# Copying transposed probabilities bank by bank, and finishing the left half of the output first

## The chip, the cores and the metric

The kernel runs on the 8 cores of one Trainium2 chip, all with the same program. Each core computes 128 of the 1024 output rows and reads all of the input; no data passes between the cores. The metric is the device time in microseconds of the slowest core; the time of a kernel is the median of its runs.

## The reference

One hybrid layer, cut to what matters here:

```python
xn = rms_norm(x, norm_pre_g)
h, b_gate, c_gate, z_conv, q, k, v, z_attn, q_idx, k_idx, w_idx = split(xn @ w_in)
y_conv = b_gate * conv3_causal(c_gate * h) * silu(z_conv)
# indexer: each query keeps its top 256 admissible keys
score = sum_h w_idx[h] * relu(q_idx[h] . k_idx)
p = softmax(where(selected, q . k / 8, -inf))      # 8 heads of 64
y_attn = (p @ v) * silu(z_attn)
y = concat([y_conv, y_attn]) @ w_out               # 1024 x 1024
return x + rms_norm(y, norm_post_g)
```

All data are float32, with SEQ = D_MODEL = 1024.

## The kernel before

**Precision.** A float32 operand of a matmul is split into a rounded part (`fp32r`, "hi") and the rest ("lo"); a product takes three matmuls (`three`, L545): hi x hi, lo x hi and hi x lo. A weight unit of 128x1024 is loaded by SyncE, rounded by ScalarE (`round_unit`, L816), and its rest is formed by GpSimd (`split_unit`, L473). TensorE waits for the rest before it uses the unit.

**Order.** The engines run in parallel and wait for each other by semaphores. Behind the selection of keys, the order of each engine's work is written out by hand in lists (L95 to L108). In `PE_STEPS` a step is

- W b.j: unit j of the block b of own projections (4: the gate of the convolution, 5: its other gate) for the core's own rows, in bank 7;
- S i: the scores of heads 2i and 2i+1;
- T a: eight transposes of head a's probabilities `Pr` into banks 2 and 3, four into each (L767);
- O a: eight matmuls of the values with head a's transposed probabilities `PT` into bank 4 (L780), for odd heads with a transpose of the attention gate `ga` behind them;
- Y: four transposes of the convolution's gate `gz`;
- F k: output unit k (k = 0 to 7, loaded units 32 to 39), accumulated into bank 0 (left half of the columns) and bank 1 (right half), three matmuls each.

In `ACT_STEPS`, h n rounds unit n, e a is the exponential of head a, t a copies and rounds the transposed probabilities to `PT` (L956), o a copies part of bank 4 to `other`, g a scales a head's gate, and ta and tc are tanh. In `DVE_STEPS`, m a masks the scores and finds the maximum (L1196), p a subtracts what t a rounded (the rest, L1206), r a is a reciprocal, o a sums a head's output and, for odd heads, makes `yTh` and `yTl` of a pair, ga, gz and gb make gates, and yq makes the convolution's four blocks of `yTh` and `yTl`. T a of head a waits until p of the head before it has read both banks; O a waits until p a is done.

**The end.** ScalarE squares bank 0 and then bank 1 with a sum over the row (L974); VectorE adds the two sums, multiplies each bank by the gain, takes the reciprocal of ScalarE's square root, scales each half, adds the residual, and two DMAs write the halves.

Of the kernel before, what the change touches and what calls it, by code (L numbers as in the profile page):

```python
# [17 lines left out]
F32 = mybir.dt.float32  # L18
# [6 lines left out]
ALU = mybir.AluOpType  # L25
ACT = mybir.ActivationFunctionType
# [4 lines left out]
P = 128  # L31
SEQ, DM = 1024, 1024
TILES = SEQ // P
KB = DM // P
HALF = 512
CHUNK = 64
TOPK = 256
HEADS, HD = 8, 64
# [12 lines left out]
EPS = 1e-6  # L51
# [18 lines left out]
OUT_UNITS = tuple(range(32, 40))  # L70
# [23 lines left out]


PE_STEPS = steps("""W1.0 W1.1 W1.2 W1.3 W2.0 W2.1 W2.2 W2.3 S0 W3.0 W3.1 S1 T0 W3.2 W3.3 T1 O0 W4.0 W4.1 S2 T2 O1 W4.2 W4.3 T3 O2
W5.0 W5.1 S3 W5.2 T4 W5.3 O3 T5 Y O4 F0 F1 T6 O5 F2 T7 F3 O6 F4 O7 F5 F6 F7""")

# [24 lines left out]
def build(nc, t_in, out):  # L125
# [16 lines left out]
    with ctx:  # L142
# [21 lines left out]
        bias, _, o_high = place("bias", [P, SEQ], BF16, o_rbc)  # L164
# [34 lines left out]
        eps, zero = small("eps", 1), small("zero", 1)  # L199
# [4 lines left out]
        sso, stdo, rstdo = small("sso", 4), small("stdo", 1), small("rstdo", 1)  # L204
# [28 lines left out]
        PT, o_PT, e = place("PT", [P, 2, TILES, 2, P], F32R, e)  # L233
# [11 lines left out]
        yTh, _, e = place("yTh", [P, KB, P], F32R, e)  # L245
# [76 lines left out]
        def unit_lo(n):  # L322
            a = place_of(n)
            return wlo[:, a, :] if a < RING else more_lo[a - RING][:]

        def unit_hi(n):
            a = place_of(n)
            return whi[:, a, :] if a < RING else more_hi[a - RING][:]
# [7 lines left out]
        def unit_is_split(n):  # L336

            return S["w_lo"], sum(1 for m in range(n + 1) if m not in CONV_UNITS)
# [203 lines left out]
        def _(pe):  # L542
            mm = nc.tensor.matmul

            def three(acc, lh, ll, rh, rl_, first, last):  # L545
                mm(acc, lh, rh, start=first, stop=False)  # L546
                mm(acc, lh, rl_, start=False, stop=False)  # L547
                return mm(acc, ll, rh, start=False, stop=last)  # L548
# [172 lines left out]
            for kind, *at in PE_STEPS:  # L721
                a = at[0] if at else None
                if kind == "W":
                    j = at[1]
                    if a == H_BLOCK and j == 0:
                        pe.wait_ge(S["v_lo"], 4)
                        pe.wait_ge(S["xg_ready"], 1)
                    if a == C_BLOCK and j == 0:
                        pe.wait_ge(S["v_lo"], TILES)
                    if a == ZA_BLOCK and j == 0:  # L730
                        pe.wait_ge(S["u_ready"], 1)
                        pe.wait_ge(S["xo_loaded"], 32)
                    if a == ZC_BLOCK and j == 0:
                        pe.wait_ge(S["gated"], 1)
                    if a == B_BLOCK and j == 0:
                        pe.wait_ge(S["gated"], 2)
                    if a in CONV_BANK:
                        conv_unit(a, j)
                    else:
                        own_unit(a, j, 7)  # L740
                if kind == "S":

                    if a == 0:
                        pe.wait_ge(S["qT_lo"], 1)
                        pe.wait_ge(S["h_ready"], 1)
                    pe.wait_ge(S["k_lo"], a + 1)
                    if a >= 1:
                        pe.wait_ge(S["s_masked"], 2 * a)
                    if a == 1:
                        pe.wait_ge(S["u_ready"], 1)  # L750
                    for n in range(2):
                        cols = slice(n * HALF, (n + 1) * HALF)
                        for q, k, first, last in ((QTh, KH, True, False), (QTh, KL, False, False), (QTl, KH, False, True)):
                            for half in range(2):
                                r = HD * half
                                i = mm(pb[s_bank(2 * a + half) + n], q[r:r + HD, a, :], k[r:r + HD, a, cols], start=first, stop=last)  # L756
                    i.then_inc(S["s_psum"], 2)
                if kind == "T":
                    pe.wait_ge(S["p_ready"], a + 1)
                    if a == 0:  # L760
                        pe.wait_ge(S["s_masked"], 2)
                    for hf in range(2):
                        if a >= 1:
                            pe.wait_ge(S["t_lo"], a)
                        for jj in range(4):
                            j = 4 * hf + jj
                            i = nc.tensor.transpose(pb[2 + hf][:, jj * P:(jj + 1) * P], Pr[:, a % 3, j * P:(j + 1) * P], ident[:])  # L767
                        i.then_inc(S["t_psum"], 1)
                if kind == "O":
                    pe.wait_ge(S["t_lo"], a + 1)  # L770
                    if a % 2:
                        pe.wait_ge(S["o_summed"], a)
                    elif a:
                        pe.wait_ge(S["ya_lo"], a // 2)
                    else:
                        pe.wait_ge(S["u_ready"], 1)
                        pe.wait_ge(S["v_lo"], TILES)

                    for j in range(TILES):
                        i = mm(pb[4][:, 0:2 * P], VP[:, j, a, :, :].rearrange("p s d -> p (s d)"),  # L780
                               PT[:, a % 2, j, :, :].rearrange("p s r -> p (s r)"), start=(j == 0), stop=(j == TILES - 1))
                    if a % 2:

                        pe.wait_ge(S["ga_scaled"], a + 1)
                        i = nc.tensor.transpose(pb[4][:, 2 * P:3 * P], ga[:, (a // 2) * P:(a // 2 + 1) * P], ident[:])
                    i.then_inc(S["o_psum"], 1)
                if kind == "Y":
                    pe.wait_ge(S["gated"], 3)
                    for b in range(CB):
                        i = nc.tensor.transpose(pb[7][:, b * P:(b + 1) * P], gz[:, b * P:(b + 1) * P], ident[:])  # L790
                    i.then_inc(S["gzT_psum"], 1)
                if kind == "F":
                    n = OUT_UNITS[a]
                    if a == 0:
                        pe.wait_ge(S["s_masked"], HEADS - 1)
                    pe.wait_ge(S["yc_lo"] if a < 4 else S["ya_lo"], a // 2 + 1 if a < 4 else a - 3)
                    pe.wait_ge(*unit_is_split(n))
                    for hf in range(2):
                        cols = slice(hf * HALF, (hf + 1) * HALF)
                        i = three(pb[hf], yTh[:, a, :], yTl[:, a, :], unit_hi(n)[:, cols], unit_lo(n)[:, cols], a == 0, a == KB - 1)  # L800
                        if a == KB - 1:
                            i.then_inc(S["out_psum"], 1)
                    if a < KB - 1:
                        i.then_inc(S["out_unit"], 1)

        @block.scalar
        def _(act):
# [128 lines left out]
            for kind, *at in ACT_STEPS:  # L936
# [15 lines left out]
                if kind == "t":  # L952
                    if a >= 2:
                        act.wait_ge(S["o_psum"], a - 1)
                    act.wait_ge(S["t_psum"], 2 * a + 2)
                    A(PT[:, a % 2, :, 0, :], banks[:, 2:4, :].rearrange("p b (j s) -> p (b j) s", s=P), ACT.Copy).then_inc(S["t_hi"], 1)  # L956
                if kind == "o":

                    act.wait_ge(S["o_psum"], a + 1)
# [7 lines left out]
                    act.wait_ge(S["p_inv"], 2 * a + 2)  # L967
                    A(ga[:, mine], ga[:, mine], ACT.Copy, scale=rinv[:, a:a + 1]).then_inc(S["ga_scaled"], 1)
            nc.scalar.preload_act_table(ACT.Sqrt)
            act.wait_ge(S["t_lo"], HEADS)  # L970
            act.wait_ge(S["ya_lo"], PAIRS)
            for n in range(2):
                act.wait_ge(S["out_psum"], n + 1)
                A(sqo[:, n * HALF:(n + 1) * HALF], pb[n], ACT.Square, accum_out=sso[:, n:n + 1]).then_inc(S["out_sq"], 1)  # L974
            act.wait_ge(S["out_step"], 1)
            A(stdo[:], sso[:, 2:3], ACT.Sqrt, bias=eps[:], scale=1.0 / DM).then_inc(S["out_std"], 1)
            act.wait_ge(S["out_ready"], 2)
            nc.scalar.dma_start(out[:, HALF:DM], oS[:, HALF:DM]).then_inc(S["stored"], 16)

# [1 line left out]
        def _(dve):  # L981
# [189 lines left out]
            for kind, *at in DVE_STEPS:  # L1171
# [30 lines left out]
                    dve.wait_ge(S["p_inv"], 2 * a + 1)  # L1202
                    V.tensor_scalar(rinv[:, a:a + 1], rinv[:, a:a + 1], half_rstd[:], None, ALU.mult).then_inc(S["p_inv"], 1)
                if kind == "p":
                    dve.wait_ge(S["t_hi"], a + 1)
                    V.tensor_tensor(PT[:, a % 2, :, 1, :], banks[:, 2:4, :].rearrange("p b (j s) -> p (b j) s", s=P),  # L1206
                                    PT[:, a % 2, :, 0, :].bitcast(F32), ALU.subtract).then_inc(S["t_lo"], 1)
                if kind == "o":

                    rows = slice(HD * (a % 2), HD * (a % 2) + HD)  # L1210
# [40 lines left out]
            for n in range(2):  # L1251
                cols = slice(n * HALF, (n + 1) * HALF)
                dve.wait_ge(S["out_sq"], n + 1)
                if n == 1:
                    V.tensor_tensor(sso[:, 2:3], sso[:, 0:1], sso[:, 1:2], ALU.add).then_inc(S["out_step"], 1)
                V.tensor_tensor(oS[:, cols], pb[n], gP[:, cols], ALU.mult).then_inc(S["out_scaled"], 1)
            dve.wait_ge(S["out_std"], 1)
            V.reciprocal(rstdo[:], stdo[:]).then_inc(S["out_step"], 1)
# [60 lines left out]
```

## Time and profile before

| what | value |
|---|---|
| median of 3 runs | 200.81 us (199.91 to 201.74) |
| the profiled execution's own time | 200.74 us |
| its span on the slowest core (core 0) | 198.9 us |
| spans of the other cores | 196.4 to 198.3 us |
| TensorE busy | 182.9 us, 92% of the span |
| VectorE, ScalarE, GpSimd busy | 66%, 63%, 61% |

A span goes from the first to the last instruction of a core. The profile of one execution stands for all; its rows give the start of an instruction in us from the span's start, its duration, engine (PE is TensorE, PEld its weight loads, DVE VectorE, ACT ScalarE, POOL GpSimd), line, operation, output and inputs, shape and count. A mark at the end gives the idle time of the engine ahead of the row, and what ended it.

### The profile page before, as it was taken

What the parts mean: (1) busy time and instruction counts of PE and PEld (TensorE: products, weight loads), DVE (VectorE), ACT (ScalarE), POOL (GpSimd) and SP (SyncE); (2) the same over time, 40 slices, a digit from 0 to 9 for tenths busy, and PEclk for the clock granted to TensorE, in tenths of its full rate; (3) what the DMA queues carried; (4) which work ended last, traced back from release to release, by engine and by line L of the source; (5) the groups of instructions that cost most, each with busy time, mean ns of one, the idle gap of its engine ahead of it and who ended that gap; (6) DMA issues with size and microseconds to landing.
All of it is one profiled execution on the core that took longest, in us unless ns stands there. A gap on an engine that the chain in (4) does not pass through costs nothing.

```text
span 198.9 us, 2796 instructions; the slowest of 8 cores (196.4 to 198.9 us)
## 1 busy us (share of the span) xinstructions
PE 182.9 (92%) x952; PEld 151.5 (76%) x952; DVE 130.4 (66%) x321; ACT 124.9 (63%) x211; POOL 121.9 (61%) x67
## 2 busy tenths in 40 slices
PE   6699999969899999999999999997999789889980
PEld 6378888857688888888888889996787577768860
DVE  0444810169947875998699999897584754794434
ACT  3476767887545736445576677662689787966550
POOL 1034000032197698793920899997999989996910
PEclk9879999999999999999999999999999999999997
DMA  4899999993827684965237179844866256383002
GB/s 105 218 333 330 340 331 332 308 311 77 233 35 210 170 227 100 306 95 129 116 54 189 79 229 318 278 141 128 289 210 216 99 213 189 143 301 109 0 0 105
DMA packets 13726, 37.77 MB, mean 190 GB/s; under 512 B 2176, under 2 KB 4608, under 8 KB 13712
## 3 DMA queue, kind: packets, MB, share of 16 engines
q1 hardware_dynamic: 13568, 37.34, 61.1%
q10 hardware_dynamic: 144, 0.26, 0.3%
q8 instruction: 7, 0.11, 0.2%
q14 instruction: 7, 0.06, 0.1%
HBM read 34.38 MB, written 0.52 MB: 175 GB/s over the span
## 4 chain that ended last, share of the span: by engine, by line
PE 58%; DVE 11%; DMA 11%; SPq 9%; issue 5%; ACT 4%; DVEq 0%; ACTq 0%
PE banks L546 14%; PE banks L548 14%; PE banks L547 14%; DMA iqraw<-w_iq 11%; PE banks L621 7%; SPq L391 4%; PE banks L756 3%; PE banks L780 2%; PE banks L767 2%; SPq L373 2%; DVE Pr L1196 2%; ACT PT L956 2%; PE banks L647 1%; DVE Kf L1018 1%; PE banks L648 1%
## 5 line engine op out<-in xcount | busy, mean ns | idle before, releaser
L473 POOL TENSOR_TENSOR wlo<-wraw,whi 128x1024 fp32r<-128x1024 f32 x25 | 59.4, 2401 | 18.5 <-ACT whi L816 9.0
L816 ACT ACTIVATE whi<-wraw 128x1024 fp32r<-128x1024 f32 x23 | 23.8, 1053 | 7.6 <-DMA wraw<-units 7.4
L546 PE MATMUL banks<-whi,xh 128*128 128x512 f32 x72 | 28.2, 392 | 0.0
L548 PE MATMUL banks<-whi,xl 128*128 128x512 f32 x72 | 28.1, 390 | 0.0
L547 PE MATMUL banks<-wlo,xh 128*128 128x512 f32 x72 | 28.0, 389 | 0.0
L546 PE MATMUL banks<-xh,whi 128*128 128x512 f32 x64 | 25.8, 403 | 0.1
L547 PE MATMUL banks<-xl,whi 128*128 128x512 f32 x64 | 25.4, 397 | 0.0
L548 PE MATMUL banks<-xh,wlo 128*128 128x512 f32 x64 | 25.4, 397 | 0.0
L913 ACT ACTIVATE junk_high<-key,cand 128x512 bf16<-128x512 int16 x16 | 11.5, 721 | 10.3 <-DVE cand L1149 10.3
L913 ACT ACTIVATE junk_low<-key,cand 128x512 bf16<-128x512 f32 x16 | 11.6, 722 | 9.0 <-DVE cand L1149 7.5
L494 POOL TENSOR_SCALAR KH<-Kf 128x1024 fp32r<-128x1024 f32 x4 | 11.1, 2774 | 9.1 <-DMA Kf<-rotG 9.1
L548 PEld LDWEIGHTS banks<-whi,xl 128*128 128x128 f32 x72 | 13.5, 188 | 2.8
L547 PEld LDWEIGHTS banks<-wlo,xh 128*128 128x128 f32 x72 | 13.5, 188 | 2.8
L546 PEld LDWEIGHTS banks<-whi,xh 128*128 128x128 f32 x72 | 13.5, 188 | 2.7
L500 POOL TENSOR_TENSOR wlo<-wraw,whi 128x512 fp32r<-128x512 f32 x1 | 1.4, 1352 | 23.1 <-ACT whi L813 23.1
L546 PEld LDWEIGHTS banks<-xh,whi 128*128 128x128 f32 x64 | 12.4, 194 | 3.6 <-DVE wlo L1000 0.8
L1196 DVE CUSTOM_DVE_ANT_0 Pr<-banks,bias 128x1024 f32<-128x1024 f32 x8 | 9.7, 1222 | 8.3 <-PE banks L756 7.0
L1206 DVE TENSOR_TENSOR PT<-banks,PT 128x1024 fp32r<-128x1024 f32 x8 | 9.8, 1224 | 7.0 <-ACT PT L956 7.0
L548 PEld LDWEIGHTS banks<-xh,wlo 128*128 128x128 f32 x64 | 12.3, 192 | 2.7
L547 PEld LDWEIGHTS banks<-xl,whi 128*128 128x128 f32 x64 | 12.3, 192 | 2.5
L990 DVE SCALAR_TENSOR_TENSOR xl<-xraw,gp,xh 128x1024 fp32r<-128x1024 f32 (+1 forms) x8 | 9.3, 1169 | 6.7 <-ACT xh L844 5.1
L473 POOL TENSOR_TENSOR more_lo<-more_raw,more_hi 128x1024 fp32r<-128x1024 f32 x5 | 12.8, 2578 | 0.0
(205 smaller groups left out, 444.7 us busy)
## 6 DMA issues: line engine op xcount, KB each, us to landing
wraw<-units SPq DMA_DIRECT2D x30, 512.0 KB, 4.5
rows<-x_rows SPq DMA_DIRECT2D x8, 512.0 KB, 18.8
xraw<-xT SPq DMA_DIRECT2D x7, 512.0 KB, 11.8
more_raw<-units SPq DMA_DIRECT2D x5, 512.0 KB, 4.2
whi_raw<-units SPq DMA_DIRECT2D x4, 512.0 KB, 6.0
iqraw<-w_iq SPq DMA_DIRECT2D x2, 520.0 KB, 20.5
adm<-admit SPq DMA_DIRECT2D x2, 512.0 KB, 5.6
xg<-own_T SPq DMA_DIRECT2D x1, 520.0 KB, 7.0
```

The costliest lines, as they stand in the source:

```text
L391: sp.dma_start(rows[t][:], t_in["x_rows"][t * P:(t + 1) * P, :]).then_inc(row_loaded[t], 16)
L473: g.tensor_tensor(unit_lo(n), unit_raw(n), unit_hi(n).bitcast(F32), ALU.subtract).then_inc(S["w_lo"], 1)
L494: g.tensor_scalar(KH[:, b, :], Kf[:, b, :], 1.0, None, ALU.mult).then_inc(S["k_hi"], 1)
L546: mm(acc, lh, rh, start=first, stop=False)
L547: mm(acc, lh, rl_, start=False, stop=False)
L548: return mm(acc, ll, rh, start=False, stop=last)
L621: i = mm(pb[CONV_BANK[b] + cb][:, 0:OWN], unit_raw(n)[:, cols], xg[:, k, :], start=(k == 0), stop=(k == KB - 1))
L816: A(unit_hi(n), unit_raw(n), ACT.Copy).then_inc(S["v_w_hi"] if n in V_UNITS else S["w_hi"], 1)
L913: A(junk_of(step)[:, HALF:SEQ], src, ACT.Sign, scale=-1.0, bias=cand[:], accum_out=below[:]).then_inc(S["below_ready"], 1)
L990: return V.scalar_tensor_tensor(xl[:, k, cols], raw, gp[:, k:k + 1], xh[:, k, cols].bitcast(F32), ALU.mult, ALU.subtract)
L1196: V.tensor_tensor_reduce(Pr[:, a % 3, :], banks[:, b0:b0 + 2, :].rearrange("p b s -> p (b s)"), bias[:], -SCALE, BIG, ALU.add, ALU.min, nm ...
L1206: V.tensor_tensor(PT[:, a % 2, :, 1, :], banks[:, 2:4, :].rearrange("p b (j s) -> p (b j) s", s=P), PT[:, a % 2, :, 0, :].bitcast(F32), AL ...
```

## The change

Two edits. The copies t a and the subtractions p a of a head are made per bank: two instructions of 128x512 for one of 128x1024, each with its own wait; so the semaphores `t_hi` and `t_lo` count two per head, T a waits per bank, and O a waits for the first half ahead of its first matmul and for the second ahead of its fifth. And F6 and F7 are replaced by G0 and G1: G0 multiplies units 6 and 7 for the left half, G1 for the right half. With the second edit goes a smaller one at the end: VectorE no longer adds the two sums of squares; it makes the first one, scaled and with epsilon, the bias of ScalarE's square root, whose input is the second one.

```diff
-W5.0 W5.1 S3 W5.2 T4 W5.3 O3 T5 Y O4 F0 F1 T6 O5 F2 T7 F3 O6 F4 O7 F5 F6 F7""")
+W5.0 W5.1 S3 W5.2 T4 W5.3 O3 T5 Y O4 F0 F1 T6 O5 F2 T7 F3 O6 F4 O7 F5 G0 G1""")
...
                     for hf in range(2):
                         if a >= 1:
-                            pe.wait_ge(S["t_lo"], a)
+                            pe.wait_ge(S["t_lo"], 2 * a - 1 + hf)
...
                 if kind == "O":
-                    pe.wait_ge(S["t_lo"], a + 1)
+                    pe.wait_ge(S["t_lo"], 2 * a + 1)
...
                     for j in range(TILES):
+                        if j == TILES // 2:
+                            pe.wait_ge(S["t_lo"], 2 * a + 2)
...
+                if kind == "G":
+
+                    cols = slice(a * HALF, (a + 1) * HALF)
+                    for k in (KB - 2, KB - 1):
+                        pe.wait_ge(S["ya_lo"], k - 3)
+                        pe.wait_ge(*unit_is_split(OUT_UNITS[k]))
+                        hi, lo = unit_hi(OUT_UNITS[k]), unit_lo(OUT_UNITS[k])
+                        i = three(pb[a], yTh[:, k, :], yTl[:, k, :], hi[:, cols], lo[:, cols], False, k == KB - 1)
+                    i.then_inc(S["out_psum"], 1)
...
-                    act.wait_ge(S["t_psum"], 2 * a + 2)
-                    A(PT[:, a % 2, :, 0, :], banks[:, 2:4, :].rearrange("p b (j s) -> p (b j) s", s=P), ACT.Copy).then_inc(S["t_hi"], 1)
+                    for hf in range(2):
+                        act.wait_ge(S["t_psum"], 2 * a + hf + 1)
+                        A(PT[:, a % 2, 4 * hf:4 * hf + 4, 0, :], pb[2 + hf].rearrange("p (j s) -> p j s", s=P), ACT.Copy).then_inc(S["t_hi"], 1)
...
             act.wait_ge(S["out_step"], 1)
-            A(stdo[:], sso[:, 2:3], ACT.Sqrt, bias=eps[:], scale=1.0 / DM).then_inc(S["out_std"], 1)
+            act.wait_ge(S["out_sq"], 2)
+            A(stdo[:], sso[:, 1:2], ACT.Sqrt, bias=sso[:, 2:3], scale=1.0 / DM).then_inc(S["out_std"], 1)
...
-                    dve.wait_ge(S["t_hi"], a + 1)
-                    V.tensor_tensor(PT[:, a % 2, :, 1, :], banks[:, 2:4, :].rearrange("p b (j s) -> p (b j) s", s=P),
-                                    PT[:, a % 2, :, 0, :].bitcast(F32), ALU.subtract).then_inc(S["t_lo"], 1)
+                    for hf in range(2):
+                        part = slice(4 * hf, 4 * hf + 4)
+                        dve.wait_ge(S["t_hi"], 2 * a + hf + 1)
+                        V.tensor_tensor(PT[:, a % 2, part, 1, :], pb[2 + hf].rearrange("p (j s) -> p j s", s=P),
+                                        PT[:, a % 2, part, 0, :].bitcast(F32), ALU.subtract).then_inc(S["t_lo"], 1)
...
-                if n == 1:
-                    V.tensor_tensor(sso[:, 2:3], sso[:, 0:1], sso[:, 1:2], ALU.add).then_inc(S["out_step"], 1)
+                if n == 0:
+                    V.tensor_scalar(sso[:, 2:3], sso[:, 0:1], 1.0 / DM, EPS, ALU.mult, ALU.add).then_inc(S["out_step"], 1)
```

The step F keeps its two halves for k = 0 to 5 and signals `out_unit` behind each of them.

## Rows read from the trace of the kernel before

**Rows 1.** Timeline of TensorE, core 0: pauses in front of W4.3, W5.0, T5, O4, F0.

```profile
158.82 0.50 PE L546 MATMUL banks<-more_hi,xo 128*128 128x512 f32 x1 [0.68 <-POOL more_lo L473]
...
162.82 0.50 PE L546 MATMUL banks<-whi,xo 128*128 128x512 f32 x1 [0.52 <-DVE gz L1184]
...
172.93 1.06 PE L767 MATMUL banks<-ident,Pr 128*128 128x128 f32 x8 [0.57 <-DVE PT L1206]
...
174.95 1.19 PE L780 MATMUL banks<-PT,VP 128*128 128x256 f32 x8 [0.52 <-DVE yTl L1222]
176.54 0.47 PE L546 MATMUL banks<-whi,yTh 128*128 128x512 f32 x1 [0.41 <-issue]
```

**Rows 2.** Timelines of the three engines at the end, 190 to 195 us.

```profile
190.42 0.29 DVE L1222 TENSOR_TENSOR yTl<-banks,yTh 128x128 fp32r<-128x128 f32 x1
...
190.86 0.39 PE L546 MATMUL banks<-whi,yTh 128*128 128x512 f32 x1
...
192.02 0.40 PE L548 MATMUL banks<-whi,yTl 128*128 128x512 f32 x1
...
192.54 0.60 ACT L974 ACTIVATE sqo<-banks 128x512 f32<-128x512 f32 x1 [2.01 <-PE banks L548]
...
193.15 0.60 ACT L974 ACTIVATE sqo<-banks 128x512 f32<-128x512 f32 x1
...
193.97 0.15 DVE L1255 TENSOR_TENSOR sso<-sso 128x1 f32<-128x1 f32 x1
194.03 0.68 DVE L1256 TENSOR_TENSOR oS<-banks,gP 128x512 f32<-128x512 f32 x1
```

**Rows 3.** Timelines of ScalarE, VectorE and TensorE from t2 to `gz`, 154 to 163 us.

```profile
154.95 1.02 ACT L956 ACTIVATE PT<-banks 128x1024 fp32r<-128x1024 f32 x1 [1.20 <-PE banks L767]
156.00 0.27 ACT L962 ACTIVATE other<-banks 64x128 f32<-64x128 f32 x1
...
160.09 1.15 ACT L951 ACTIVATE Pr<-Pr,nmax 128x1024 f32<-128x1024 f32 x1 [1.49 <-DVE nmax L1196]
...
161.36 0.69 ACT L948 ACTIVATE tz<-banks,half_rstd 128x512 f32<-128x512 f32 x1
...
156.01 1.23 DVE L1206 TENSOR_TENSOR PT<-banks,PT 128x1024 fp32r<-128x1024 f32 x1 [0.90 <-ACT PT L956]
...
158.83 1.21 DVE L1196 CUSTOM_DVE_ANT_0 Pr<-banks,bias 128x1024 f32<-128x1024 f32 x1
...
162.08 0.69 DVE L1184 SCALAR_TENSOR_TENSOR gz<-tz,banks 128x512 f32<-128x512 f32 x1 [2.03 <-ACT tz L948]
...
160.09 0.40 PE L548 MATMUL banks<-more_hi,xo 128*128 128x512 f32 x1
...
161.12 1.19 PE L780 MATMUL banks<-PT,VP 128*128 128x256 f32 x8
```

**Rows 4.** Timelines of ScalarE at t6 and of TensorE at T7.

```profile
180.53 1.03 ACT L956 ACTIVATE PT<-banks 128x1024 fp32r<-128x1024 f32 x1 [2.90 <-PE banks L767]
...
182.51 0.39 PE L548 MATMUL banks<-more_hi,yTl 128*128 128x512 f32 x1
182.97 1.06 PE L767 MATMUL banks<-ident,Pr 128*128 128x128 f32 x8
```

**Rows 5.** Timelines of ScalarE and VectorE at t4, p4 and gb.

```profile
170.50 1.03 ACT L956 ACTIVATE PT<-banks 128x1024 fp32r<-128x1024 f32 x1
...
171.56 1.23 DVE L1206 TENSOR_TENSOR PT<-banks,PT 128x1024 fp32r<-128x1024 f32 x1 [0.26 <-ACT PT L956]
172.70 0.74 DVE L1188 SCALAR_TENSOR_TENSOR gz<-banks,half_rstd,gz 128x512 f32<-128x512 f32 x1
```

**Rows 6.** Timelines of GpSimd (units 28 and 29, 30 to 32) and TensorE at W5.2.

```profile
158.72 4.75 POOL L473 TENSOR_TENSOR wlo<-wraw,whi 128x1024 fp32r<-128x1024 f32 x2
164.52 7.11 POOL L473 TENSOR_TENSOR wlo<-wraw,whi 128x1024 fp32r<-128x1024 f32 x3 [1.05 <-ACT whi L816]
...
167.37 0.51 PE L546 MATMUL banks<-whi,xo 128*128 128x512 f32 x1
```

More of the change, by code:

```diff
@@ L799, in _ @@
                         cols = slice(hf * HALF, (hf + 1) * HALF)
[L800 to L804, printed above, removed]
+                        i = three(pb[hf], yTh[:, a, :], yTl[:, a, :], unit_hi(n)[:, cols], unit_lo(n)[:, cols], a == 0, False)
+                    i.then_inc(S["out_unit"], 1)
         @block.scalar
@@ L969, in _ @@
             nc.scalar.preload_act_table(ACT.Sqrt)
-            act.wait_ge(S["t_lo"], HEADS)
+            act.wait_ge(S["t_lo"], 2 * HEADS)
             act.wait_ge(S["ya_lo"], PAIRS)
```

## Prediction

> **What bounds the kernel now.** I read the page's busy shares first (TensorE far ahead of the rest), then the granted clock by stage (full through the attention stage and the output projection), and then TensorE's timeline from the first attention head to the last output unit, looking only for the marked pauses. All times are those of core 0, the slowest. TensorE pauses in front of W4.3 (and W4.2) for GpSimd's splits, in front of W5.0 for `gz`, of T5 for `PT`, of O4 for `yTl`, and of F0 for nothing that the profile names; by the code it is `yc_lo` [rows 1]. From F0 to the end it runs without a marked pause. The timelines of the other seven cores have the same pauses.
>
> An idle column understates a pause, because a matmul is drawn 0.39 us long but the next one starts 0.23 us after it: 192.02 - 190.86 = 1.16 us holds five such spacings [rows 2]. So I count from start to start. Before W5.0: O2 starts at 161.12 and its eight matmuls take about 1.0 us, so W5.0 could start at 162.12 and starts at 162.82, a loss of 0.70 [rows 1, 3]. Before T7: the matmul ahead starts at 182.51, T7 could start at 182.74 and starts at 182.97, a loss of 0.23 that no idle column shows [rows 4].
>
> **The split copies: what one costs.** Per head, ScalarE's copy of 128x1024 (1.02 us) becomes two of 128x512 and VectorE's subtraction of 128x1024 (1.23 us) two of 128x512. The nearest rows of 128x512 from PSUM are ScalarE's square, 0.60, and VectorE's product, 0.68 [rows 2, 3]. Unoverlapped, a pair costs 2 x 0.60 - 1.02 = 0.18 more on ScalarE and 2 x 0.68 - 1.23 = 0.13 more on VectorE. Neighbours overlap: the instruction behind p4 starts 1.14 after it though p4 lasts 1.23 [rows 5], so 0.09 is hidden at each border. With that a pair costs 0.09 more on ScalarE and 2 x (0.68 - 0.09) - 1.14 = 0.04 on VectorE. I take 0.07 on each engine, between 0 and 0.15 or so. The Trainium skill speaks against the edit: "VectorE: DVE Perf Modes", section on the TRN2 errata, says that latency is exposed between instructions, so that many small tiles pay it each time; its 120 cycles from PSUM would be an estimated 0.125 us per extra VectorE instruction. By that figure the sum below would lose some 0.05 us of its second term; the rows give less, since neighbours overlap. TensorE's extra wait in the middle of O costs nothing: the spacing of 0.23 above runs across a step border with two met waits [rows 2].
>
> **Where the earlier copies are on the path: W5.0.** W4.3 itself starts when GpSimd has split its unit [rows 1], and GpSimd works through without a pause until 163.47 [rows 6], so what is gained ahead of W4.3 (heads 0 and 1) is swallowed there. Behind it, W5.0 waits for `gz`, which waits for the tanh on ScalarE (161.36), queued behind e5 (160.09), which waited 1.49 us for m5 on VectorE (158.83), queued behind o1, r3 and p2 (156.01), which waited for copy t2 (154.95), before which ScalarE sat idle for 1.20 us waiting for T2 [rows 3]. That is where halves help. A transpose group takes 1.06 us for eight [rows 4], so its first bank is complete about 0.47 us sooner: the first half of t2 starts at 154.95 - 0.47 = 154.48 and ends at 155.08; the second starts with the second bank at 154.97. VectorE was idle for 0.90 in front of p2, so it is free at 155.11 and runs the first half then; the pair ends 0.90 - 0.07 = 0.83 sooner, at about 156.3. o1 behind it also needs ScalarE's copy of O1's rows, which this edit doesn't move; it ends at 156.00 + 0.27 = 156.27, in time. So m5 moves to 158.00, and e5 from 160.09 to 159.26. e5 with its accumulator read holds ScalarE for 1.27 (160.09 to 161.36), so the tanh could start at 160.53; its other wait, W4.3's last matmul, ends at 160.09 + 0.39 = 160.48. Both allow about 160.53, so `gz` ends at 162.08 + 0.69 - 0.83 = 161.94, ahead of O2's end. The loss of 0.70 in front of W5.0 goes. What is late next is GpSimd: unit 29 is split at 158.72 + 4.75 = 163.47, and W5.1 would want it at 162.12 + 6 x 0.23 = 163.50. W5.2 moves from 167.37 to 166.67. Its unit 30 starts when ScalarE has rounded it, which stands behind t3 and moves some 0.7 sooner with the tanh; GpSimd's start then moves from 164.52 to about 163.8 and the split ends 2.37 later at 166.2 [rows 6]. Unit 31 follows at 168.5, against W5.3, which stands six matmuls (1.4) and eight transposes (0.8) behind W5.2, at 168.9. Term one: **-0.70** (-0.43 in the first rival).
>
> **T5, O4, F0.** Everything from the last score group (S3) to t4 follows W5 by -0.70. T5 then no longer waits for all of p4, but that pause (0.57) is not won, because O4 behind it waits for `ya_lo` and F0 for `yc_lo`, both at the end of a VectorE queue that works almost without pause: m7, p4, gb, o3, yq. p4 starts at 171.56 behind 0.26 of idle time, so VectorE was free of m7 at 171.30; the difference is its wait for t4, which starts at 170.50 and ends 1.03 later [rows 5]. With halves the first copy is there at 170.50 + 0.60 + 0.05 = 171.15, so p4 starts when m7 is done: 0.26 sooner, less 0.07 for the second instruction. Term two: **-0.19** (-0.26 to -0.11 with the prices above).
>
> **T7.** Its first half needs only the first half of p6. ScalarE stands idle for 2.90 in front of t6, waiting for T6 [rows 4], so as in head 2 the halves begin sooner, and the second is done before T7 asks for it, and the start-to-start loss goes: **-0.23** (0 to -0.23). Elsewhere behind F0 TensorE is full and its cover hides the halves' 0.07 each; if that cover were gone, they would show as 0.07 per head.
>
> **Left half first.** The same twelve matmuls run in another order, so the last one ends no sooner. F7's left half now stands three matmuls earlier, where before the change F6's right half ran (190.86), and it needs the last `yTl`, which ends at 190.42 + 0.29 = 190.71 [rows 2]. W5.0 starts 0.05 behind the end of `gz`, and the first matmul behind a pause is drawn 0.50 long for 0.39 [rows 1, 3]. So F7's left half could start at 190.76: a margin of 0.10 that doesn't grow, as the chain from O7 to `yTl` moves along with O7. Between 0 and 0.15 is lost. I take +0.05. At the end, the left square runs 0.70 sooner, but the right square stays bound: it starts at 193.15, by the left one and by the last matmul at once. Left behind its last matmul by 192.54 - 192.02 = 0.52, the right one would start at 192.02 + 3 x 0.23 + 0.52 = 193.23. Against this the sum on VectorE (193.97) goes from in front of the product at 194.03, which moves up by 0.06 [rows 2]. Between -0.06 and +0.08, I take 0. The square root now waits for ScalarE's own square and not for VectorE, but the reciprocal still stands behind the product in VectorE's queue, so that gives nothing. No DMA and no queue of SyncE is moved; the loads released by F0 only start sooner.
>
> **Sum.** -0.70 - 0.19 - 0.23 + 0.05 = -1.07 us, against the profiled execution's own 200.74 (span 198.9, 1.84 around it): 199.67. That execution lies within 0.1 of the median of the runs, 200.81, which would become 199.74. I say 199.7, some 0.5% less.
>
> **Rivals.** (1) *GpSimd caps W5.* Unit 29 has a margin of 0.03, and if the rounding of unit 30 stays where it is, its split ends at 164.52 + 2.37 = 166.89 and W5.2 can gain 0.43 at most. GpSimd's pause of 1.05 before 164.52, put down to ScalarE [rows 6], speaks for it, the place of that rounding behind the tanh against it. Then term one is -0.43, and the time 199.94. (2) *Slower: two instructions for one and no earlier start.* Copies reach ScalarE when it is still busy, so no half starts sooner, and p2, t4 and p4, all on the path to F0, pay 0.15 each: +0.45, with 0.15 for the pause in front of F7's left half: 201.3. It decides where ScalarE has no idle time before t2; the row shows 1.20. This is also the case in which the change doesn't do what it says. (3) *More:* the pauses in front of O4 and F0 also close (0.52 and 0.41 idle [rows 1]), if VectorE's queue from m7 to yq shortens by more than its one wait; then 199.67 - 0.93 = 198.7. Against it is that p4's idle time was only 0.26 [rows 5].
>
> **How the numbers follow.** Forecast 0.62 (by the bounds of terms two, three and the end from -1.25 to -0.58, so 199.5 to 200.2), GpSimd cap 0.18, slower 0.10, more 0.10. About 1%, 2 us, is what a measurement of this kernel can tell from no change; the runs before lie from 199.91 to 201.74. The first two cases hold 0.8 and are one range; I widen it by 0.6, two thirds of those runs' 0.9 to either side, since a median of few runs scatters less than one run: 198.9 to 200.8. Faster by over 1% is the third rival and a little scatter, 0.13; slower by over 1% takes the second rival and scatter, 0.06; within 1% 0.81.
>
> **What the profile after would show.** t2's first half at about 154.5 and m5 at about 158.0, counted from the same W4.3; no pause in front of W5.0; VectorE without idle time between m7 and p4; still pauses in front of O4 and F0; T7 0.23 behind its neighbour; F7's left half without more than 0.15 of a pause; the right square no sooner behind the last matmul than before. I am wrong if W5.0 still waits for `gz` or W5.1 to W5.3 for GpSimd, if a half costs far over 0.7 us, or if a wait shows up between O7 and the end.

## The result and the profile after

The changed kernel takes 199.42 us (median of 13 runs, 197.58 to 220.7) against 200.79 for the kernel before (13 runs, 199.46 to 202.75). The ratio is 0.9926, with a 95% interval of 0.9903 to 0.9949: 0.74% less, a gain whose interval excludes no change and that stays below 1%. The profiled execution has a span of 197.3 us (core 7, the slowest; the others 195.0 to 196.8) and an own time of 199.05. Executions in which a die ran at a lower granted clock, or that took over 1.5% longer than the fastest of the same kernel, are left out of all ratios, and e3 below has six cores in its medians for the first reason.

The slowest core is another one than before, and the cores start the attention stage at different times. So the traces are compared by a common mark: GpSimd's splits that begin with unit 21, which start when the bias is there and run on GpSimd without a pause. Before (core 0), and after (core 7), timeline of GpSimd:

```profile
136.61 11.83 POOL L473 TENSOR_TENSOR wlo<-wraw,whi 128x1024 fp32r<-128x1024 f32 x5 [1.16 <-DVE bias L1168]
```

```profile
136.50 11.83 POOL L473 TENSOR_TENSOR wlo<-wraw,whi 128x1024 fp32r<-128x1024 f32 x5 [1.16 <-DVE bias L1178]
...
158.60 4.78 POOL L473 TENSOR_TENSOR wlo<-wraw,whi 128x1024 fp32r<-128x1024 f32 x2
163.63 7.12 POOL L473 TENSOR_TENSOR wlo<-wraw,whi 128x1024 fp32r<-128x1024 f32 x3 [0.25 <-ACT whi L824]
```

The marks lie 0.11 apart, so a row of core 7 after, plus 0.11, stands against a row of core 0 before. GpSimd's work has not moved (158.72 and 158.60); its pause before unit 30 shrank from 1.05 to 0.25 [rows 6], because the rounding that it waits for now ends sooner.

TensorE after, core 7; against [rows 1], [rows 2] and [rows 4]:

```profile
158.71 0.50 PE L546 MATMUL banks<-more_hi,xo 128*128 128x512 f32 x1 [0.69 <-POOL more_lo L473]
...
160.99 1.19 PE L782 MATMUL banks<-PT,VP 128*128 128x256 f32 x8
162.02 0.39 PE L546 MATMUL banks<-whi,xo 128*128 128x512 f32 x1
...
163.43 0.50 PE L546 MATMUL banks<-whi,xo 128*128 128x512 f32 x1
163.77 0.40 PE L547 MATMUL banks<-wlo,xo 128*128 128x512 f32 x1
...
166.61 0.50 PE L546 MATMUL banks<-whi,xo 128*128 128x512 f32 x1
...
171.43 1.04 PE L767 MATMUL banks<-ident,Pr 128*128 128x128 f32 x8
172.43 0.66 PE L792 MATMUL banks<-ident,gz 128*128 128x128 f32 x4
173.89 1.19 PE L782 MATMUL banks<-PT,VP 128*128 128x256 f32 x8 [0.80 <-DVE yTl L1234]
175.48 0.47 PE L546 MATMUL banks<-whi,yTh 128*128 128x512 f32 x1 [0.41 <-issue]
...
181.46 0.39 PE L548 MATMUL banks<-more_hi,yTl 128*128 128x512 f32 x1
181.69 1.03 PE L767 MATMUL banks<-ident,Pr 128*128 128x128 f32 x8
...
186.32 1.11 PE L782 MATMUL banks<-PT,VP 128*128 128x256 f32 x8
187.26 0.27 PE L787 MATMUL banks<-ident,ga 128*128 128x128 f32 x1
187.29 0.48 PE L546 MATMUL banks<-whi,yTh 128*128 128x512 f32 x1
...
189.48 0.41 PE L546 MATMUL banks<-whi,yTh 128*128 128x512 f32 x1
189.73 0.39 PE L547 MATMUL banks<-wlo,yTh 128*128 128x512 f32 x1
```

W4.3 (158.71) still waits for GpSimd. The pause before W5.0 is gone: O2 starts at 160.99 and W5.0 1.03 later, when O2's matmuls are through. In its place W5.1 waits for GpSimd: it starts at 163.43, 0.05 behind the split of unit 29 (158.60 + 4.78 = 163.38), is drawn 0.50 long, and the next matmul starts 0.34 behind it instead of 0.23. No idle column marks that. T5 (171.43) waits no more. But the pauses before O4 and F0 stay, and the one before O4 is drawn longer, 0.80 for 0.52 [rows 1]: T5 and Y end sooner, and what O4 waits for has not moved as far. T7 stands one spacing (181.69 - 181.46 = 0.23) behind its neighbour instead of two [rows 4].

ScalarE and VectorE of the same core, against [rows 3] and [rows 5]:

```profile
154.01 1.09 ACT L965 ACTIVATE PT<-banks 128x512 fp32r<-128x512 f32 x2 [0.41 <-PE banks L767]
...
158.79 1.16 ACT L959 ACTIVATE Pr<-Pr,nmax 128x1024 f32<-128x1024 f32 x1 [0.73 <-DVE nmax L1206]
...
160.40 0.69 ACT L956 ACTIVATE tz<-banks,half_rstd 128x512 f32<-128x512 f32 x1 [0.37 <-PE banks L548]
...
169.74 1.09 ACT L965 ACTIVATE PT<-banks 128x512 fp32r<-128x512 f32 x2
170.71 1.16 ACT L959 ACTIVATE Pr<-Pr,nmax 128x1024 f32<-128x1024 f32 x1
```

```profile
154.64 1.29 DVE L1218 TENSOR_TENSOR PT<-banks,PT 128x512 fp32r<-128x512 f32 x2
...
157.53 1.21 DVE L1206 CUSTOM_DVE_ANT_0 Pr<-banks,bias 128x1024 f32<-128x1024 f32 x1
...
161.12 0.69 DVE L1194 SCALAR_TENSOR_TENSOR gz<-tz,banks 128x512 f32<-128x512 f32 x1 [2.37 <-ACT tz L956]
...
170.43 1.28 DVE L1218 TENSOR_TENSOR PT<-banks,PT 128x512 fp32r<-128x512 f32 x2
171.63 0.74 DVE L1198 SCALAR_TENSOR_TENSOR gz<-banks,half_rstd,gz 128x512 f32<-128x512 f32 x1
```

The tanh (160.40) is now released by TensorE, W4.3's last matmul, and no longer by its place behind step e5. `gz` ends at 161.12 + 0.69 = 161.81, 0.21 ahead of W5.0. At head 4, VectorE's pair (170.43) stands without a pause, where 0.26 was marked before.

### The profile page after: what moved, and what is told of

Same layout as the page of the kernel before. It is cut to its first block, busy times and chain, and to the rows that moved or that the text cites. A ratio compares the mean times of both kernels' runs of the same rounds, so it can differ in the third digit from the quotient of the medians.

```text
span 197.3 us, 2815 instructions; the slowest of 8 cores (195.0 to 197.3 us)
## 1 busy us (share of the span) xinstructions
PE 182.2 (92%) x952; PEld 151.3 (77%) x952; DVE 131.2 (67%) x329; ACT 125.2 (63%) x219; POOL 122.6 (62%) x67
## 4 chain that ended last, share of the span: by engine, by line
PE 24%; DVE 23%; SPq 15%; POOL 11%; ACT 11%; DMA 8%; issue 6%; DVEq 1%
DMA wraw<-units 8%; PE banks L546 6%; POOL wlo L473 6%; PE banks L548 6%; PE banks L547 6%; ACT junk_high L921 5%; SPq L391 4%; SPq L370 4%; ACT junk_low L921 3%; DVE ge L1157 3%; DVE VP L1038 3%; DVE cand L1159 3%; PE banks L782 3%; POOL more_lo L473 2%; SPq L373 2%
## 5 line engine op out<-in xcount | busy, mean ns | idle before, releaser
L959 ACT ACTIVATE Pr<-Pr,nmax 128x1024 f32<-128x1024 f32 x8 | 9.2, 1150 | 5.1 <-DVE nmax L1206 5.1
```

The lines of the kernel that those rows point to most:

```text
L959: A(Pr[:, a % 3, :], Pr[:, a % 3, :], ACT.Exp, bias=nmax[:, a:a + 1], scale=-1.0, accum_out=rsum[:, a:a + 1]).then_inc(S["p_ready"], 1)
```

## The experiments

All are cut from the changed kernel. From here on e1 to e9 are runs; where the exponential of a head is meant, it is called a step, as step e5. The mark is the one above; a number is the median over the cores of the time from it to a step's first matmul (F0 after on core 7: 175.48 - 136.50 = 38.98). Two columns are other times: "to scaling" goes from the start of the last matmul to the first of the two scalings that end VectorE's work (the expectations call it the last scaling), and "end" from the mark to the last instruction; spans are given to 0.1, so "end" is good to 0.05. Where W5.0 starts as early as after, medians of kernels that share the code ahead of a step agree to 0.05, and the cores of one kernel to 0.1; ahead of that point, and in kernels where W5.0 waits for `gz`, the cores of one kernel differ by up to 0.35. The mark itself lies anywhere from 133.9 to 139.0 us from core to core and from run to run. All edits lie behind it, so the ratios scatter more than the columns.

| kernel | T2 | W5.0 | F0 | T7 | last matmul | to scaling | end | ratio to before (95%) |
|---|---|---|---|---|---|---|---|---|
| before | 17.31 | 26.38 | 40.09 | 46.52 | 56.29 | 2.11 | 62.38 | |
| after | 16.94 | 25.52 | 38.99 | 45.20 | 54.88 | 1.96 | 60.82 | 0.9926 (0.9903 to 0.9949) |
| e1 | 17.00 | 25.52 | 38.98 | 45.18 | 54.83 | 2.11 | 60.94 | 0.9924 (0.9895 to 0.9953) |
| e2 | 17.54 | 26.69 | 40.51 | 47.03 | 56.80 | 1.96 | 62.88 | 1.0033 (0.9998 to 1.0069) |
| e3 | 17.53 | 25.80 | 39.58 | 46.09 | 55.85 | 2.11 | 62.11 | 0.9969 (0.9936 to 1.0002) |
| e4 | 17.51 | 26.67 | 40.09 | 46.27 | 55.92 | 2.10 | 62.18 | 0.9994 (0.9974 to 1.0014) |
| e5 | 17.38 | 26.44 | 40.16 | 46.57 | 56.35 | 1.96 | 62.39 | 1.0010 (0.9978 to 1.0041) |
| e6 | 17.36 | 25.62 | 39.35 | 45.77 | 55.53 | 2.11 | 61.64 | 0.9953 (0.9918 to 0.9988) |
| e7 | 17.46 | 26.52 | 39.95 | 46.14 | 55.78 | 2.11 | 61.83 | 0.9997 (0.9961 to 1.0032) |
| e8 | 16.96 | 25.53 | 38.98 | 45.18 | 54.85 | 1.96 | 60.80 | 0.9952 (0.9922 to 0.9982) |
| e9 | 16.95 | 25.53 | 38.99 | 45.20 | 54.87 | 2.03 | 61.01 | 0.9928 (0.9892 to 0.9964) |
| v1 | 16.97 | 25.52 | 38.66 | 44.87 | 54.54 | 1.96 | 60.62 | 0.9920 (0.9891 to 0.9950) |
| v2 | 16.92 | 25.52 | 38.30 | 44.91 | 54.57 | 1.96 | 60.58 | 0.9942 (0.9912 to 0.9973) |
| v3 | 16.94 | 25.53 | 38.32 | 44.52 | 54.20 | 1.96 | 60.22 | 0.9888 (0.9849 to 0.9928) |

**e1: the halves alone.** F6 and F7 in the old order, and the old sum of squares.

```diff
-W5.0 W5.1 S3 W5.2 T4 W5.3 O3 T5 Y O4 F0 F1 T6 O5 F2 T7 F3 O6 F4 O7 F5 G0 G1""")
+W5.0 W5.1 S3 W5.2 T4 W5.3 O3 T5 Y O4 F0 F1 T6 O5 F2 T7 F3 O6 F4 O7 F5 F6 F7""")
```

> The split copies alone: F6 and F7 and the sum at the end as before the change. I measure from the start of W4.3 (held by GpSimd in both kernels) to W5.0, to F0, to the last matmul and to the last instruction, as the median of the cores: before 4.17, 17.89, 34.08 and 40.16 us, after 3.33, 16.79, 32.67 and 38.61. My theory (the halves close the pauses at W5.0, T7 and part of F0): 3.33, 16.79, 32.7 and 38.76, a time 1.4 us below before, 0.15 above the whole change. Rival (the left half first brings half of the gain, by letting the end start sooner): same W5.0, but a last instruction at 39.4 or later, 0.7 us below before.

Every step up to the last matmul lies where the whole change has it (54.83 and 54.88), and the ratio is the same. The halves make the gain up to there; behind the last matmul the old 2.11 is back, and e1 ends 0.12 behind the changed kernel.

**e2, e3, e4: no halves, halves for head 2 alone, halves for heads 4 and 6 alone.** A head that isn't halved signals by two, so that the counts stay. e2 has the new order and the new square root, e3 and e4 the old ones.

```diff
+HALVED = ()        # e2; (2,) in e3; (4, 6) in e4
...
+A(PT[:, a % 2, :, 0, :], banks[:, 2:4, :].rearrange("p b (j s) -> p (b j) s", s=P), ACT.Copy).then_inc(S["t_hi"], 2)
```

> The left half first alone, with its bias in place of the sum, and whole copies. My theory: W5.0 at 4.17 and F0 at 17.89 as before; the last matmul at 34.08 to 34.2 (a pause of 0 to 0.1 in front of F7's left half, whose margin is 0.10); behind the last matmul 5.94 for 6.08; a time 0.05 to 0.15 us below before. Rival (the left square, done 0.70 us sooner, shortens the end by as much): 0.7 us below before, with under 5.5 us behind the last matmul.

> Only head 2's copy and subtraction are split; the other heads and the end as before the change. My theory (head 2 stands in front of m5, e5, the tanh, gz and W5.0): W5.0 at 3.33, F0 at 17.05, the last matmul at 33.24, the last instruction at 39.32: 0.84 us below before, over half of the change. Rival one (GpSimd caps W5): W5.0 at 3.33, but F0 at 17.4 or later, 0.4 us below. Rival two (halves help only where all heads have them, through the transposes that start sooner): no gain.

> Only heads 4 and 6 are split, the end as before. My theory (the terms are independent: p4 starts when m7 is done, T7 no longer waits): W5.0 at 4.17, F0 at 17.63, the last matmul at 33.5 to 33.6, the last instruction at 39.6: 0.5 to 0.6 us below before. Rival (the later terms only come with the first one, since the pauses there are set by what W5 releases): below 0.1 us.

The three didn't isolate what they were to isolate: T2, ahead of which e3 and e4 copy whole heads as the kernel before does, came 0.2 later than there, and e2 lost more with every head, up to 0.5 at its last matmul. Timelines of ScalarE and VectorE at head 2 of e2, core 0:

```profile
153.35 1.03 ACT L966 ACTIVATE PT<-banks 128x1024 fp32r<-128x1024 f32 x1 [1.25 <-PE banks L768]
```

```profile
154.48 1.23 DVE L1222 TENSOR_TENSOR PT<-banks,PT 128x1024 fp32r<-128x1024 f32 x1 [0.99 <-ACT PT L966]
```

VectorE starts 154.48 - 154.38 = 0.10 behind the copy's end; before it was 156.01 - 155.97 = 0.04 [rows 3]. The runs that follow put this down to the signal by two (last section), a cost that I brought in and neither kernel has. So the three were made again with signals by one.

**e5, e6, e7: the same, counted by the halves that there are.**

```diff
+def parts(a):
+    return sum(2 if b in HALVED else 1 for b in range(a))
...
-A(PT[:, a % 2, :, 0, :], banks[:, 2:4, :].rearrange("p b (j s) -> p (b j) s", s=P), ACT.Copy).then_inc(S["t_hi"], 2)
+A(PT[:, a % 2, :, 0, :], banks[:, 2:4, :].rearrange("p b (j s) -> p (b j) s", s=P), ACT.Copy).then_inc(S["t_hi"], 1)
```

> The left half first alone again, with the copies and their semaphores exactly as before the change: every copy counts one. (In the first try each whole copy raised its semaphore by two, and VectorE started 0.10 us behind the copy's end for 0.035 before.) I now measure from the start of GpSimd's split of unit 21, behind the selection: before, as the median of the cores, T2 at 17.31, W5.0 at 26.38, F0 at 40.09, T7 at 46.52, the last matmul at 56.29, and the last scaling on VectorE 2.11 us behind that. My theory: the same up to F0, the last matmul at 56.29 to 56.35, and 1.96 behind it: a time 0.1 to 0.15 below before. Rival (the first try was slower for another reason, the order of F6 and F7 or its waits): W5.0 at 26.6 again or the last matmul over 56.5, a time above before.

> Only head 2's copy and subtraction split, all others as before with counts of one. My theory: T2 at 17.31 as before, W5.0 at 25.55 (0.83 sooner, now held by O2 and W4.3), F0 at 39.26, the last matmul at 55.46: a time 0.8 below before. Rival (GpSimd's splits of units 29 to 31 hold W5): W5.0 at 25.55 but F0 at 39.6 or later, 0.4 below before or less.

> Only heads 4 and 6 split, all others as before with counts of one. My theory: W5.0 at 26.38, F0 at 39.83 (0.26 sooner), T7 at 46.04 (0.22 more), the last matmul at 55.7 to 55.8: a time 0.5 below before. Rival (the pauses behind W5 close only when W5 is sooner): F0 at 40.09, the last matmul over 56.1, a time within 0.2 of before.

e5, left half first without halves, is the kernel before up to the last matmul (56.35 and 56.29) and 0.15 shorter behind it. Its ratio can't tell it from no change. e6, head 2 alone, has W5.0 0.76 sooner and keeps that to the last matmul (55.53, 0.76 sooner). e7, heads 4 and 6 alone, changes nothing up to W5.0, which follows T2 by 9.06 as before (its cores start the stage some 0.15 later); from there F0 comes 13.43 later instead of 13.71, T7 another 6.19 instead of 6.43, and the last matmul 9.64 instead of 9.77: 0.65 less from W5.0 on. Its ratio is inconclusive, the trace isn't. 0.76 + 0.65 = 1.41 is what the whole change has at the last matmul (56.29 - 54.88). That the sum fits to the last digit is chance: the whole change has 0.86 of it up to W5.0, 0.10 more than e6, and 0.55 behind it, 0.10 less than e7. TensorE of e6, core 0, has no pause in front of W5.0 (161.24, 1.04 behind O2):

```profile
157.91 0.50 PE L554 MATMUL banks<-more_hi,xo 128*128 128x512 f32 x1 [0.69 <-POOL more_lo L481]
...
160.20 1.20 PE L790 MATMUL banks<-PT,VP 128*128 128x256 f32 x8
161.24 0.40 PE L554 MATMUL banks<-whi,xo 128*128 128x512 f32 x1
```

Core 5 has none either. On the other six W5.0 still waits for `gz` and lies up to 0.23 later (25.61 to 25.76), where the whole change has 25.50 to 25.57 on all eight: this is what the halves of heads 0 and 1 are worth at W5.0.

**e8: TensorE waits for whole heads again,** the copies stay halved.

```diff
-pe.wait_ge(S["t_lo"], 2 * a - 1 + hf)
+pe.wait_ge(S["t_lo"], 2 * a)
...
-pe.wait_ge(S["t_lo"], 2 * a + 1)
+pe.wait_ge(S["t_lo"], 2 * a + 2)
```

> The whole change, but TensorE waits for both halves of the rest at once: T a for all of head a-1, O a for all of head a in front of its first matmul. After the change: W5.0 at 25.52, F0 at 38.99, T7 at 45.20, the last matmul at 54.88. My theory (the gain comes from ScalarE and VectorE starting sooner, not from TensorE's finer waits): T5 0.3 later, as p4 ends then, but F0, T7 and the last matmul as with the change within 0.05, and the same time. Rival (the finer waits carry a part): F0 or T7 0.2 to 0.6 later, a time as much above the change.

T5 has a pause again (it starts 35.37 behind the mark, after the change 34.94), and O4 and F0 lie where they were. TensorE, core 4:

```profile
169.80 1.06 PE L767 MATMUL banks<-ident,Pr 128*128 128x128 f32 x8 [0.27 <-DVE PT L1216]
...
171.81 1.19 PE L780 MATMUL banks<-PT,VP 128*128 128x256 f32 x8 [0.51 <-DVE yTl L1232]
173.41 0.47 PE L546 MATMUL banks<-whi,yTh 128*128 128x512 f32 x1 [0.41 <-issue]
```

The medians of the table are those of the changed kernel to 0.03, and the intervals of the two ratios overlap. The finer waits on TensorE are worth nothing; the gain is in the copies and subtractions, which start on a bank while the other is still being filled, and end sooner. What each of the two is worth alone, no run shows.

**e9: left half first, with the old sum.**

```diff
-A(stdo[:], sso[:, 1:2], ACT.Sqrt, bias=sso[:, 2:3], scale=1.0 / DM)
+A(stdo[:], sso[:, 2:3], ACT.Sqrt, bias=eps[:], scale=1.0 / DM)
...
+if n == 1:
+    V.tensor_tensor(sso[:, 2:3], sso[:, 0:1], sso[:, 1:2], ALU.add)
```

> The whole change, but the sum of the two squares as before: VectorE adds them in front of the second product, and epsilon is the bias again. Behind the last matmul VectorE's second product starts after 1.31 us and the last scaling after 2.11 before the change, and after 1.15 and 1.96 with it. My theory now (I had taken 0 for the end: the earlier left square frees VectorE of its first product in time, which is worth 0.09, and the sum taken from in front of the second product 0.06): 1.24 and 2.05 here. Rival (the new bias alone gives the 0.15): 1.31 and 2.11.

The last scaling starts 2.03 behind the last matmul: of the 0.15, 0.08 come from the order and 0.07 from the sum.

**v1, v2, v3: the pauses in front of O4 and F0,** by another order on VectorE and ScalarE. v1 takes the reciprocals r6 out from in front of yq. v2 also moves m7 behind yq and t4 to the front of ScalarE's steps. v3 moves m7 on, behind o4, with steps e7 and t6 moved along.

```diff
-VectorE  m6 m7 p4 gb o3 r6 yq p5 o4 p6
+v1       m6 m7 p4 gb o3 yq r6 p5 o4 p6
+v2       m6 p4 gb o3 yq r6 m7 p5 o4 p6
+v3       m6 p4 gb o3 yq r6 p5 o4 m7 p6
-ScalarE  h33 e6 g4 g5 t4 e7 o3 h34 t5 h35 o4 g6 h36 t6 h37 o5
+v2       h33 t4 e6 g4 g5 o3 h34 t5 h35 o4 g6 h36 e7 t6 h37 o5
+v3       h33 t4 e6 g4 g5 o3 h34 t5 h35 o4 h36 h37 g6 t6 e7 o5
```

> The whole change, with head 6's two small reciprocal instructions moved behind yq in VectorE's list. They stand in front of yq (173.66 to 173.98 in the profile of the change), and F0 waits for yq. My theory (the pause in front of F0 is VectorE's queue, the profile's issue is yc_lo): F0 0.32 sooner, from 38.99 to 38.67, the last matmul from 54.88 to 54.56, a time 0.3 below the change. Rival (F0's 0.41 of idle time is TensorE's own, as the profile's word issue has it): no gain.

> The whole change, with more taken from in front of O4 and F0: m7 and r6 move behind yq in VectorE's list, and in ScalarE's t4 moves in front of e6, and e7 behind h36. My theory: o3 is then held only by O3 itself, 0.32 sooner, and yq by 0.65: O4 at 0.32 and F0 at 0.65 to 0.68 sooner (38.3), the last matmul at 54.2, a time 0.65 below the change and about 1% below before. Rival (m7 and e7, moved, hold p5, T6 or T7): F0 at 38.3, but T7 at 45.0 and the last matmul at 54.7 or later.

> As the version before this (m7 and r6 behind yq, t4 in front of e6), but m7 behind o4 instead of in front of p5, since there it held p5, T6 and O5 by 0.4 us; on ScalarE h36 and h37 go in front of g6, and e7 behind t6. Measured from GpSimd's unit 21: F0 at 38.30, T7 at 44.91 and the last matmul at 54.57 in the version before this. My theory: F0 at 38.30, T7 at 44.51, the last matmul at 54.18, 0.7 sooner than with the change; a time 0.65 below the change, 1% below before. Rival (e7 in its new place is late for T7, or the rounding behind it makes GpSimd late for units 38 and 39): T7 at 44.9 again, or a pause in front of F7's left half and the last matmul at 54.5.

v1 has F0 0.33 sooner and keeps it. So the pause that the profile names "issue" was a wait for `yc_lo`, that is for VectorE's queue, as the prediction read it from the code. v2 has F0 0.69 sooner, but its last matmul only 0.31, since m7 in its new place holds p5 and T6, as its rival had it. VectorE and then TensorE of v2, core 0, and TensorE of v3, core 2:

```profile
174.48 1.22 DVE L1206 CUSTOM_DVE_ANT_0 Pr<-banks,bias 128x1024 f32<-128x1024 f32 x1
175.62 1.29 DVE L1218 TENSOR_TENSOR PT<-banks,PT 128x512 fp32r<-128x512 f32 x2
...
177.12 0.28 DVE L1227 TENSOR_TENSOR yf<-banks,other 64x128 f32<-64x128 f32 x1
```

```profile
176.10 0.40 PE L548 MATMUL banks<-more_hi,yTl 128*128 128x512 f32 x1
176.45 1.16 PE L767 MATMUL banks<-ident,Pr 128*128 128x128 f32 x8
177.55 1.19 PE L782 MATMUL banks<-PT,VP 128*128 128x256 f32 x8
```

```profile
176.65 0.40 PE L548 MATMUL banks<-more_hi,yTl 128*128 128x512 f32 x1
176.89 1.04 PE L767 MATMUL banks<-ident,Pr 128*128 128x128 f32 x8
177.68 1.19 PE L782 MATMUL banks<-PT,VP 128*128 128x256 f32 x8
```

In v2 m7 (174.48) stands in front of p5 (175.62) and o4, whose sum ends at 177.12 + 0.28 = 177.40. T6 needs p5 and starts 0.35 behind its neighbour instead of 0.24 as in v3, and O5, which writes the bank that o4 reads, starts 1.10 behind T6 instead of 0.79: 0.42 together, and the table has lost 0.40 between F0 and T7. v3 puts m7 behind p5 and o4 and keeps 0.68 at the last matmul. It is the fastest kernel of the study by its trace and by its ratio; against the changed kernel it wasn't timed directly, and the two intervals overlap.

## Why the prediction was right, and where its terms were off

The forecast was 199.7; the time is 199.42. Its sum was -1.07; the traces have 60.82 - 62.38 = -1.56, and the ratio is 0.0074 x 200.8 = -1.49. The mechanism of each edit was right, and of the three rivals only a small part of the first took place. The interval of the ratio holds gains from 1.0 to 1.95 us, so the time alone hardly tells the forecast's 1.07 from the 1.56 of the traces; the traces do. The missing 0.49 lies in the terms, by the table:

**W5.0: predicted -0.70, measured -0.86.** On core 0, the one that was read, W5.0 went from 26.21 to 25.52, -0.69. But that core had the least to gain. Before, W5.0 followed T2 by 9.05 to 9.06 on every core, and T2 lay from 17.16 (core 0) to 17.47, by when the core's first score group had started (T2 is 16.52 to 16.57 behind that on all eight). After, W5.0 follows O2, which follows GpSimd's split, and that is equal on all cores: 25.50 to 25.57. A loss that ends at a common bound is larger on cores that were later. The prediction looked whether the other cores have the same pauses, not how long they are.

**"What is gained ahead of W4.3 is swallowed there" holds for W4.3 and not for head 2.** The halves of heads 0 and 1 bring T2 0.37 sooner, since T2 stands ahead of the units that GpSimd holds. So t2 starts at 154.01 + 0.11 = 154.12 and not at 154.48, and step e5 0.36 sooner than predicted too. Then the tanh waits for W4.3's last matmul, and the lead ends there (160.40 + 0.11, predicted 160.53). On the cores with a late T2 that lead is needed: run e6, without it, has W5.0 0.10 later in the median.

**F0: predicted -0.19, measured -0.24** (from W5.0 to F0 13.71 and 13.47). p4 stands without idle time behind m7, as said; the pauses before O4 and F0 stayed, as said; T5's is gone and worth nothing, by e8.

**T7: predicted -0.23, measured -0.22** (from F0 to T7 6.43 and 6.21).

**T7 to the last matmul: predicted +0.05, measured -0.09** (9.77 and 9.68). F7's left half costs less than was taken: 189.48 to 189.73 is 0.25 for 0.23, so +0.02. What failed is the reading that TensorE runs there without a loss: from O7 to F5 it took 1.04 to 1.06 before and 0.97 to 0.98 after (187.29 - 186.32 = 0.97), also in run e7, and 1.03 to 1.06 in run e5. So this gain is of the halves. No idle column marks it; it is the same blind spot that the prediction had found at T7 and not looked for elsewhere. By the code O7 also waits for VectorE's sum o6. Before, TensorE and VectorE on core 0:

```profile
187.61 1.20 PE L780 MATMUL banks<-PT,VP 128*128 128x256 f32 x8
```

```profile
187.18 0.28 DVE L1215 TENSOR_TENSOR yf<-banks,other 64x128 f32<-64x128 f32 x1
```

After, VectorE on core 7:

```profile
185.74 0.28 DVE L1227 TENSOR_TENSOR yf<-banks,other 64x128 f32<-64x128 f32 x1
```

The sum ended 0.15 ahead of O7 before (187.61 - 187.46) and 0.30 after (186.32 - 186.02). That o6 is what held O7 is read from this and from the code; no run isolates it.

**End: predicted 0, measured -0.15** (2.11 and 1.96). The prediction saw that the right square is bound by the last matmul, and so it is; it overlooked VectorE's queue. Before, core 0:

```profile
193.36 0.69 DVE L1256 TENSOR_TENSOR oS<-banks,gP 128x512 f32<-128x512 f32 x1 [2.65 <-ACT sqo L974]
...
194.83 1.41 DVE L1263 SCALAR_TENSOR_TENSOR oS<-oS,rstdo,xr 128x512 f32<-128x512 f32 x2
```

The left product starts at 193.36 and held the sum until 193.97 [rows 2]. After, the left square comes early, and its product is done before the right one's turn. ScalarE's right square and VectorE, core 7:

```profile
191.79 0.60 ACT L983 ACTIVATE sqo<-banks 128x512 f32<-128x512 f32 x1 [0.63 <-PE banks L548]
```

```profile
191.37 0.68 DVE L1268 TENSOR_TENSOR oS<-banks,gP 128x512 f32<-128x512 f32 x1
192.51 0.69 DVE L1268 TENSOR_TENSOR oS<-banks,gP 128x512 f32<-128x512 f32 x1 [0.47 <-ACT sqo L983]
193.12 0.15 DVE L1270 RECIPROCAL rstdo<-stdo 128x1 f32<-128x1 f32 x1
193.32 1.41 DVE L1275 SCALAR_TENSOR_TENSOR oS<-oS,rstdo,xr 128x512 f32<-128x512 f32 x2
```

e9 splits the 0.15 into 0.08 for the order and 0.07 for the sum; the latter is the 0.06 that the prediction worked out and then set off against a delay of the right square that didn't come: that square starts 0.43 behind the start of the last matmul in both kernels (193.15 - 192.72 and 191.79 - 191.36), where the prediction took 0.52 from the left one.

**The price of a pair.** 0.07 per engine was taken. From the pair's start to the next instruction's it is 171.63 - 170.43 = 1.20 on VectorE for 1.14 before [rows 5], and on ScalarE 170.71 - 169.74 = 0.97, where step e7 stood 171.42 - 170.50 = 0.92 behind t4 before: 0.06 and 0.05. ScalarE before, core 0:

```profile
171.42 1.14 ACT L951 ACTIVATE Pr<-Pr,nmax 128x1024 f32<-128x1024 f32 x1
```

The Trainium skill's "VectorE: DVE Perf Modes", section on the TRN2 errata, from whose 120 cycles from PSUM the prediction had estimated 0.125 us per extra VectorE instruction, does not fit (its sentence on many small tiles speaks of SBUF latency, which the prediction left out). The trace shows half of that: two halves of 0.68 to 0.69 take 1.20 from start to start, so 0.08 of each is hidden by the next.

**Rivals.** Of the first (GpSimd caps W5) a small part came true, and with it a sign by which the prediction called itself wrong, W5.1 waiting for GpSimd. On all eight cores W5.1 starts 0.05 behind the split of unit 29, and the matmul behind it 0.34 later. The margin of 0.03 that the prediction saw there was not enough. In run e6 cores 0 and 5 show the same; on the other six, where W5.0 comes later and the split is done 0.22 or more ahead, the spacing is 0.23. From W5.0 to W5.2 it took 166.61 - 162.02 = 4.59 for 4.55 before [rows 1, 6], a loss of only 0.04, because before, the spacing of 0.34 stood behind the first matmul of W5.0: its 0.11 moved from W5.0 to W5.1. Unit 30 came sooner, as the sum had it. The second (no earlier start) is refuted by ScalarE's rows, where the idle time in front of t2 fell from 1.20 to 0.41. The third (pauses at O4 and F0 close) did not happen; v1 and v3 show that VectorE's order held them, and that 0.68 lay there.

What stays open: how much of v3's 0.68 over the changed kernel shows in the time, since the two weren't timed against each other; what the halved copies and the halved subtractions are worth each; and whether o6 is what held O7.

## What to carry to other kernels

Cutting a copy at the PSUM bank pays where the copying engine, or the one that works on its copy, stands idle waiting for the whole, and there only by its critical heads; finer waits at the reader gain nothing if another operand comes later. Measure a stall on every core before summing it: if its far end is a common bound, the core read may be the one with the least to gain. Count TensorE's losses from start to start at every step border, and read the queues of all engines at the end of a kernel, where nothing covers a product that stands in the way.

## What the runs showed of the hardware

An instruction of ScalarE that raises its semaphore by two lets the waiter go later. VectorE, idle and waiting for the copy, started 0.10 us behind the copy's end in all 56 cases of e2 (signal by two; seven heads on eight cores, at the eighth it wasn't idle), and 0.03 in the same 56 of the kernel before (by one); in e5, which has the code of e2 but for the counts and TensorE's waits on them, it was 0.03 again. Some 0.07 us per signal, with VectorE's subtractions signalling by two as well, made 0.16 at T2, 0.35 at F0 and 0.45 at the last matmul (e2 against e5), as much as a third of what the change gains. Why the second count costs time the traces don't show.
